# A block-wise triangular inversion kept as a product, and score matmuls issued in another order

**Trace summary.** The page is one execution under the profiler, slowest core; times in us unless marked ns, Lnnn a source line. Parts: engine busy times, 40 slices in busy tenths (PEclk is TensorE's granted clock), DMA queues, the critical chain, the costliest instruction groups (busy, mean ns, idle before and its releaser), DMA issues.

```text
span 1926.8 us, 25110 instructions
## 1 busy us (share of the span) xinstructions
PE 1837.1 (95%) x10358; PEld 1107.9 (57%) x10358; DVE 1023.1 (53%) x1714; ACT 635.0 (33%) x1052; POOL 364.3 (19%) x294
## 2 busy tenths in 40 slices
PE   6999999999999998999999999999999999999996
PEld 4777877887788776888743333333333333333332
DVE  7456655665652546433554554544545445463557
ACT  5323322332242556111423233232332323323234
POOL 0334323423343322445100000000000000000001
PEclk9999999999999998999999999999999999999999
DMA  8222222222222221553989999999999999999998
GB/s 281 70 66 77 56 67 66 66 66 67 66 75 66 66 66 44 197 165 128 352 337 418 426 427 427 427 426 426 427 428 427 426 426 426 428 426 426 420 426 341
DMA packets 147267, 503.39 MB, mean 261 GB/s; under 512 B 16680, under 2 KB 107048, under 8 KB 117840
## 3 DMA queue, kind: packets, MB, share of 16 engines
q1 hardware_dynamic: 142208, 492.70, 65.0%
q0 software_dynamic: 4944, 9.05, 1.2%
HBM read 496.88 MB, written 13.76 MB: 265 GB/s over the span
## 4 chain that ended last, share of the span: by engine, by line
PE 67%; DMA 22%; DVE 7%; ACT 2%; issue 2%; POOL 0%; SPq 0%; POOLq 0%; DVEq 0%; ACTq 0%
DMA ring<-in_w_up 21%; PE bank L2445 17%; PE bank L2019 10%; PE bank L2020 9%; PE bank L2021 9%; PE bank L2454 4%; PE bank L2418 4%; DVE half L1400 2%; PE bank L2169 1%; PE bank L2160 1%; PE bank L2178 1%; DVE att L1606 1%; DVE sc L1601 1%; DVE sc L1621 1%; PE bank L2474 1%
## 5 line engine op out<-in xcount | busy, mean ns | idle before, releaser
L2445 PE MATMUL bank<-ring,xbT 128*64 128x512 f32 x2048 | 469.4, 601 | 30.4 <-DMA ring<-in_w_up 29.7
L779 POOL TENSOR_TENSOR wlo<-raw,whi 128x512 fp32r<-128x512 f32 x232 | 312.7, 1379 | 524.5 <-ACT whi L909 369.6
L1853 DVE TENSOR_TENSOR r<-r,bank 128x512 f32<-128x512 f32 x464 | 287.5, 682 | 180.9 <-PE bank L2418 180.9
L2445 PEld LDWEIGHTS bank<-ring,xbT 128*64 128x64 f32 x2048 | 145.3, 137 | 306.3 <-issue 303.8
L2019 PE MATMUL bank<-hTh,wlo 128*128 128x512 f32 x704 | 299.3, 425 | 1.4 <-POOL wlo L779 0.8
L2020 PE MATMUL bank<-hTl,whi 128*128 128x512 f32 x704 | 276.8, 393 | 0.0
L2021 PE MATMUL bank<-hTh,whi 128*128 128x512 f32 x704 | 276.2, 392 | 0.0
L2454 PE MATMUL bank<-ring,hidT 128*64 128x512 f32 x976 | 216.3, 595 | 0.5 <-ACT hidT L1201 0.5
L1858 DVE TENSOR_TENSOR yhl<-yw,yhl 64x512 fp32r<-64x512 f32 x120 | 82.7, 690 | 207.6 <-ACT yhl L1223 204.8
L825 POOL DMA_INDIRECT xb<-h_scr,idx_tok x32 | 31.7, 992 | 835.2 <-PE bank L2430 825.6
L909 ACT ACTIVATE whi<-raw 128x2048 fp32r<-128x2048 f32 x50 | 95.6, 1913 | 198.4 <-PE bank L2021 198.4
(11 more groups left out here) (364 smaller groups left out, 2041.2 us busy)
## 6 DMA issues: line engine op xcount, KB each, us to landing
ring<-in_w_down SPq DMA_DIRECT2D x61, 2048.0 KB, 23.6
ring<-in_w_gate SPq DMA_DIRECT2D x59, 2048.0 KB, 25.9
ring<-in_w_up SPq DMA_DIRECT2D x59, 2048.0 KB, 21.4
raw<-in_w_in SPq DMA_DIRECT2D x44, 1024.0 KB, 5.7
raw<-in_w_o SPq DMA_DIRECT2D x16, 1024.0 KB, 5.1
ring<-in_w_gate SPq DMA_DIRECT2D x10, 1024.0 KB, 10.9
ring<-in_w_up SPq DMA_DIRECT2D x10, 1024.0 KB, 7.5
xt<-in_x SPq DMA_DIRECT2D x4, 1024.0 KB, 8.9
```

Source lines behind the costliest of these rows:

```text
L779: i = pool.tensor_tensor(wlo[sl][:, part, :], raw[sl][:, :].rearrange("p (k n) -> p k n", k=KD)[:, part, :], whi[sl][:, part, :].bitcast(F ...
L1853: dve.tensor_tensor(v, v, comb_bank(q, tt)[:, :], ALU.add).then_inc(comb_done, 1)
L2445: i = mm(GU[SLOTS * h:SLOTS * (h + 1), :], xT_[:, k, :], w[:, at_ * F:(at_ + 1) * F], start=k == 0, stop=k == KD - 1)
```

**Old kernel.**

| | us |
|---|---|
| median of 3 runs | 1930.67 |
| lowest, highest | 1928.47, 1933.01 |
| span of the profiled execution | 1926.8 |
| TensorE busy in it | 1837.1 (95%) |
| VectorE busy | 1023.1 (53%) |
| ScalarE busy | 635.0 (33%) |
| TensorE busy from 366 to 431 us (one head) | 64.87 of 65.00 |
| TensorE busy from 680 to 720 us (attention) | 39.77 of 40 |

**Computes.**

```python
# delta-rule heads: chunks of 64 tokens, 8 heads
L = jnp.where(strict, jnp.einsum('nbhik,nbhjk->nbhij', kb, kc) * decay, 0.0)
sol = triangular_solve(L + eye, rhs, left_side=True, lower=True, unit_diagonal=True)
u, w = sol[..., :dv], sol[..., dv:]
# ... a scan over the chunks with u and w

# sliding-window attention: 16 query heads of width 64, 4 key heads
s = jnp.einsum('bnqhgd,bnkhd->bhgnqk', qc, kb) * (d ** -0.5)
s = jnp.where(valid, s - slopes * dist, -jnp.inf)
p = softmax(concatenate([s, sink], -1))[..., :-1]
```

**Patch.** Instead of X and its transpose, the kernel keeps Z = L X in one PSUM bank and its transpose in another and lets both accumulate there over the levels; VectorE makes a masked, negated copy of Z and a plain copy of the transpose per level. X is formed once at the end, as I - Z. All six levels now run on both diagonal blocks in two groups of matmuls, followed by one feed of four, and the corner is a step of its own. The feed ahead of the inversion is 10 instead of 14. GpSimd selects the strict lower triangle for L in a pass of its own. VectorE's level 0 is gone. Score matmuls alternate between the row halves (r = 0, 1) within a token tile.

```diff
@@ -102,9 +101,7 @@
     for l in range(LEVELS):
         b = 1 << l
         m = (i // (2 * b) == j // (2 * b)) & (i % (2 * b) >= b) & (j % (2 * b) < b)
-        k[:, K_MASK + l * H:K_MASK + (l + 1) * H] = np.concatenate([m[:H, :H], m[H:, H:]])
-        if l == 0:
-            k[:, K_M1T:K_M1T + H] = np.concatenate([m.T[:H, :H], m.T[H:, H:]])
+        k[:, K_MASK + l * H:K_MASK + (l + 1) * H] = (1.0 if l == 0 else -1.0) * np.concatenate([m[:H, :H], m[H:, H:]])
     a = np.zeros((P, J_END), np.float32)
     key = np.arange(2 * P)[None, :] - P
     seen = (key // CHUNK >= i // CHUNK - 1) & (key // CHUNK <= i // CHUNK)
@@ -200,8 +197,8 @@
             T[n] = at("gd_" + n, o, [P, S])
             o += 2 * KB
         x64 = at("x64", ATT + 2 * KB * names.index("X"), [P, TT, H])
-        xt64 = at("xt64", ATT + 2 * KB * names.index("X") + KB, [P, TT, H])
-        a64 = at("a64", ATT + 2 * KB * names.index("A"), [P, TT, H])
+        zt64 = at("zt64", ATT + 2 * KB * names.index("X") + KB, [P, TT, H])
+        a64 = [at(f"a64_{i}", ATT + 2 * KB * names.index("A") + KB * i, [P, TT, H]) for i in range(2)]
         vn = at("vn", o, [P, P]); o += 512
         rr = at("rr", o, [P, P]); o += 512
         st = at("st", o, [P, P]); o += 512
@@ -792,7 +787,9 @@
             def iteration(it, gdn=True, last=False):
                 if gdn:
                     pool.wait_ge(dec_exp, it)
-                    ed = T["Ed"][:, :].rearrange("p (c i) -> p c i", c=TT)
+                    ed, es = (T[name][:, :].rearrange("p (c i) -> p c i", c=TT) for name in ("Ed", "LT"))
+                    pool.affine_select(out=es, in_=ed, compare_op=ALU.is_ge, fill=0.0, base=-1,
+                                       pattern=[[0, TT], [-1, P]], channel_multiplier=1).then_inc(dec, 1)
                     pool.affine_select(out=ed, in_=ed, compare_op=ALU.is_ge, fill=0.0, base=0,
                                        pattern=[[0, TT], [-1, P]], channel_multiplier=1).then_inc(dec, 1)
                 for j in range(0 if gdn else 1, 4):
@@ -1450,30 +1447,25 @@
                 dve.wait_ge(kn_step, nth(n, KN, 3))
 
             def gdn1(n):
-                dve.wait_ge(dec, n)
+                dve.wait_ge(dec, nth(n, 2, 0))
                 dve.wait_ge(gram_qk, nth(n, 2, 0))
                 for c in range(TT):
                     i = dve.scalar_tensor_tensor(out=tiles("L")[:, c, :], in0=B0[:, c * P:(c + 1) * P],
-                                                 scalar=kn[:, K_L, c:c + 1], in1=tiles("Ed")[:, c, :],
+                                                 scalar=kn[:, K_L, c:c + 1], in1=tiles("LT")[:, c, :],
                                                  op0=ALU.mult, op1=ALU.mult)
                 i.then_inc(LA_done, 1)
                 dve.wait_ge(gram_qk, 2 * n)
                 dve.wait_ge(gc_row, n)
+                dve.wait_ge(dec, 2 * n)
                 dve.tensor_tensor(T["A"][:, :], B1[:, :], T["Ed"][:, :], ALU.mult).then_inc(LA_done, 1)
                 dve.wait_ge(LA_done, nth(n, 2, 0))
                 for h in range(2):
                     i = dve.tensor_tensor(x64[HALVES[h], :, :], diag("L", h), mask(0, HALVES[h]), ALU.mult)
                 i.then_inc(x_init, 1)
-                dve.wait_ge(x_init, nth(n, 4, 0))
+                dve.wait_ge(x_init, nth(n, 2, 0))
                 dve.tensor_tensor(x64[:, :, :], wide(K_ID64), x64[:, :, :], ALU.subtract).then_inc(x_init, 1)
 
             def values(n):
-                dve.wait_ge(tr_done, nth(n, 2, 0))
-                for h in range(2):
-                    i = dve.tensor_tensor(xt64[HALVES[h], :, :], diag("LT", h), wide(K_M1T, HALVES[h]), ALU.mult)
-                i.then_inc(x_init, 1)
-                dve.wait_ge(x_init, nth(n, 4, 2))
-                dve.tensor_tensor(xt64[:, :, :], wide(K_ID64), xt64[:, :, :], ALU.subtract).then_inc(x_init, 1)
                 dve.wait_ge(kn_root, n)
                 dve.reciprocal(kn[:, K_V, :], kn[:, K_V, :]).then_inc(kn_step, 1)
                 dve.wait_ge(kn_step, nth(n, KN, 4))
@@ -1486,27 +1478,26 @@
                                          op0=ALU.mult, op1=ALU.mult).then_inc(q_sq, 1)
 
             def level(l, n):
-                dve.wait_ge(lx, nth(n, LEVELS, l))
-                if l == 0:
+                dve.wait_ge(z_ps, nth(n, LEVELS + 1, l - 1))
+                if l == 1:
                     dve.wait_ge(tr_ps, nth(n, 4, 2))
-                if l < LEVELS - 1:
-                    dve.tensor_tensor(a64[:, :, :], ps64(B0), mask(l + 1), ALU.mult).then_inc(am, 1)
-                    dve.wait_ge(xa, nth(n, LEVELS - 1, l))
-                    if l:
-                        dve.wait_ge(xu, nth(n, LEVELS - 1, l - 1))
-                    used = HALVES[0] if l == LEVELS - 2 else slice(0, P)
-                    dve.tensor_tensor(x64[used, :, :], x64[used, :, :], ps64(B1, used), ALU.subtract).then_inc(xu, 1)
-                else:
-                    dve.tensor_copy(a64[HALVES[1], :, :], ps64(B0, HALVES[1])).then_inc(am, 1)
-                dve.wait_ge(xat, nth(n, LEVELS, l))
-                if l < LEVELS - 2:
-                    dve.tensor_tensor(xt64[:, :, :], xt64[:, :, :], ps64(B2), ALU.subtract).then_inc(xtu, 1)
-                elif l == LEVELS - 2:
-                    for h in range(2):
-                        i = dve.tensor_tensor(diag("XT", h), xt64[HALVES[h], :, :], ps64(B2, HALVES[h]), ALU.subtract)
-                    i.then_inc(xtu, 1)
-                else:
-                    dve.tensor_scalar(tiles("XT")[HALVES[0], :, HALVES[1]], ps64(B2, HALVES[0]), -1.0, None, ALU.mult).then_inc(xtu, 1)
+                dve.tensor_tensor(a64[l % 2][:, :, :], ps64(B1), mask(l), ALU.mult).then_inc(a_done, 1)
+                dve.wait_ge(zt_ps, nth(n, LEVELS + 1, l - 1))
+                dve.tensor_copy(zt64[:, :, :], ps64(B2)).then_inc(zt_done, 1)
+
+            def inverse_blocks(n):
+                dve.wait_ge(z_ps, nth(n, LEVELS + 1, LEVELS - 1))
+                dve.tensor_tensor(x64[HALVES[0], :, :], wide(K_ID64, HALVES[0]), ps64(B1, HALVES[0]), ALU.subtract).then_inc(x_done, 1)
+                dve.wait_ge(zt_ps, nth(n, LEVELS + 1, LEVELS - 1))
+                for h in range(2):
+                    i = dve.tensor_tensor(diag("XT", h), wide(K_ID64, HALVES[h]), ps64(B2, HALVES[h]), ALU.subtract)
+                i.then_inc(zt_done, 1)
+
+            def inverse_corner(n):
+                dve.wait_ge(z_ps, (LEVELS + 1) * n)
+                dve.tensor_copy(a64[0][HALVES[1], :, :], ps64(B0, HALVES[1])).then_inc(a_done, 1)
+                dve.wait_ge(zt_ps, (LEVELS + 1) * n)
+                dve.tensor_scalar(tiles("XT")[HALVES[0], :, HALVES[1]], ps64(B0, HALVES[0]), -1.0, None, ALU.mult).then_inc(zt_done, 1)
 
             def scan(n, between):
                 for c in range(TT):
@@ -1547,14 +1538,14 @@
                     values(it)
                 if not last:
                     conv(it, 0)
-                if gdn:
-                    level(0, it)
-                    level(1, it)
-                for l in range(2, LEVELS):
+                for l in range(1, LEVELS):
                     if gdn:
                         level(l, it)
-                    if not last:
+                    if not last and l > 1:
                         conv(it, 1, [l - 2])
+                if gdn:
+                    inverse_blocks(it)
+                    inverse_corner(it)
                 if not last:
                     decay_columns(it + 1)
 
@@ -1597,7 +1588,7 @@
                 if r == 0 and u < UNITS - 1:
                     W(dve, pt_ps, 4 * u)
                 for tp in range(2):
-                    dve.wait_ge(sc_ps, 4 * u + (2 * r + tp + 1))
+                    dve.wait_ge(sc_ps, 4 * u + (2 * tp + r + 1))
                     dve.scalar_tensor_tensor(out=sc_of(u)[:, r, tp, :, :], in0=dist[:, tp:tp + 2, :],
                                              scalar=sl[:, 0, 2 * j + r:2 * j + r + 1],
                                              in1=score_bank(u, r, tp)[:, :].rearrange("p (a b) -> p a b", a=2),
@@ -2142,46 +2133,43 @@
                 for c in range(TT):
                     i = pe.transpose(BS[:, c * P:(c + 1) * P], ch("v", c), ident)
                 i.then_inc(tr_ps, 1)
-                feed(14)
+                feed(10)
 
                 pe.wait_ge(tr_done, 2 * n)
-                pe.wait_ge(x_init, 4 * n)
+                pe.wait_ge(x_init, 2 * n)
                 for l in range(LEVELS):
                     if l:
-                        pe.wait_ge(xu, nth(n, LEVELS - 1, l - 1))
-                    last = l == LEVELS - 1
-                    if last:
-                        for c in range(TT):
-                            i = mm(B0[HALVES[1], c * H:(c + 1) * H], ch("LT", c)[HALVES[0], HALVES[1]], x64[HALVES[0], c, :],
-                                   start=True, stop=True)
-                    else:
-                        for c in range(TT):
-                            for r in HALVES:
```

(73 more changed lines are left out.)

**Effect.** Slower: a run takes 1.2% more time than it did.

| | before | after |
|---|---|---|
| median, us | 1931.84 (4 runs, 1928.47 to 1934.01) | 1954.96 (4 runs, 1953.29 to 1956.74) |
| ratio | | 1.0124, 95% interval 1.0112 to 1.0136 |
| span of the profiled execution | 1926.8 | 1955.1 |
| one head, from output norm to output norm | 65.0 to 65.2 | 68.1 to 68.2 |
| the last head, counted the same way | 64.40 | 61.54 |

The change makes the kernel 23 us slower. The page's first lines of after: TensorE executes fewer matmuls and is busy 12 us less, in a span that is 28 us longer.

A forecast was written before the change was run, and what follows sets the result against it. TensorE was taken to set the pace in the delta-rule heads, any new wait being lost at once. Seven heads 2 us longer and the last 2.8 shorter gave +11 us, scores 0: 1941.5 us, range 1933 to 1949.

The forecast's parts named there:

- The direction: Whole kernel: slower by over 0.2% given 0.82, within 0.2% 0.08, faster by over 0.2% 0.10.
- the two waits: Inversion in seven heads: TensorE idle 1.4 us ahead of level 1 and 3.4 us ahead of level 3, together 4.8.
- the case that both waits are hidden: Heads: strips complete sooner against VectorE than placed, the 22 us come through, 1908 us; faster by over 0.2% given 0.10.
- What TensorE saves: Inversion: fewer groups of small matmuls and feed re-entries, 2.8 us less a head, 22 us in eight heads.
- 4.8, less 2.8: 2 us longer in seven heads: Delta-rule heads: TensorE's new idle time less its saved work, with the last head 2.8 us shorter: +11 us.
- The scores: Attention's score matmuls: TensorE time saved becomes waiting, 0, at most -4 us, +3 if the row halves do not overlap.

**Why the prediction was wrong.**

**The direction and the two waits were right, the size was half, and the price of a wait was wrong.** I forecast 11 us more (1941.5, range 1933 to 1949) and the kernel took 23 us more. The main cause of the slowdown is that in seven of the eight heads TensorE now waits twice for VectorE, 1.44 and 3.08 us, and that the longer wait also halves TensorE's clock for 3.4 us, which costs 1.5 us more. With everything else of the change left in and only the projection steps moved back, fourteen ahead of the inversion instead of ten, both waits vanished and the kernel took 1912.96 us, a ratio of 0.9917 to the kernel before; the forecast had 1908 for the case that both waits are hidden.

**What TensorE saves: right.** The forecast was 2.8 us a head from fewer groups of small matmuls and fewer re-entries into the feed. The last head, which has no taps to wait for, went from 64.40 to 61.54 us, 2.9 less; without waits the other heads take 61.92 instead of 65.0 to 65.2.

**The two waits: right in place and cause.** The forecast was 1.4 us ahead of level 1, behind the four taps, and 3.4 ahead of level 3, behind the tap on strip two. The trace has 1.44 and 3.08. The 3.4 was also a slip in the sum: its own terms, 2.5 us of ScalarE's copies, 1.1 of the tap and 0.9 of VectorE's two copies, less 1.4 of TensorE's work, make 3.1, as measured. The reason is VectorE's program order: with ten projection steps ahead of the inversion in place of fourteen, strip two ends two steps behind level 2, and level 3 wants two copies that VectorE makes only behind the first tap on that strip. With each tap on strip two moved one level later the long wait was gone, and the kernel took 1923.67 us.

**The step that failed: "4.8, less 2.8: 2 us longer in seven heads".** It counted a wait of TensorE at its own length. The forecast has no term for what an idle TensorE does to the clock. A head went from 65.0 to 68.14 us, not to 67.0. In one head of the changed kernel the granted clock was 1.00 up to the end of the long wait, 0.50 from 467 to 470 us, and matmuls of 0.23 us apart were then 0.43 apart. Filling that wait with twelve matmuls that nobody needs brought the head from 68.14 to 66.62 us and the kernel to 1938.22 (10.6 of these 16.7 us are the seven heads, 4.7 the entry of the experts, below), so it is idleness that costs the 1.5 us and not the wait for VectorE as such; the short wait alone left the clock at 1.00. The Trainium skill, "TensorE: Matmul & The Clock Gate", section "What's actually happening", says that the array's clock passes through a gate that is set by how busy TensorE has been recently, with throttled as the default state; the trace agrees (0.50 behind the idle stretch, 1.00 again after 4.2 us of matmuls).

Seven times 1.52 us are 10.6 us. In the profiles the stretch up to the last head's norm became 19.7 us longer where the forecast said 11. The low clock covers more than that gap of 8.5; against it stand a long wait 0.3 us a head shorter and a saving 0.3 us a head larger than forecast. The rest of the missing time lies behind the heads (below).

| a head, us | |
|---|---|
| kernel before | 65.0 to 65.2 |
| no wait (fourteen steps ahead of the inversion) | 61.92 |
| short wait only (taps on strip two one level later) | 63.45 |
| both waits, the long one filled with matmuls | 66.62 |
| both waits, as changed | 68.14 |

**The scores: right within its range.** The forecast was 0, at most -4, +3 without overlap. The halves overlap (2.00 us a unit, 2.96 before), and the new order alone took 1930.58 us, a ratio of 1.0002: the chain over VectorE and ScalarE sets a unit's length. The Trainium skill, same page, section "Part 3: Packing small matmuls — row/col tiling", says that matmuls in different row groups run at the same time; the trace agrees that they overlap; here the time fell by a third and not by half.

**Two terms behind the heads were not in the forecast.** The end of attention, from the scores of the last unit but one to the output projection, takes 27.7 us in place of 26.1 in the profiled execution. The low clock that both kernels have there lasts 20.5 us instead of 10.2. Neither the new score order alone nor the changed kernel with fourteen steps ahead of the inversion shows it (26.1 us each), so that order does not do it by itself, and why the clock stays low for longer is open. And at the entry of the experts TensorE stands for 5.17 us behind the first transposes, with no releaser in the profile, where the kernel before stands for 0.44. This wait stood in the three profiles with the changed kernel's program length (5.17, 5.31 and 5.47 us), and in none of the two that differ from it only by filler matmuls. In each of the three a transfer of the instruction queue begins within the wait, 2.6 us before its end, and in none of the other four profiles does one lie in the same stretch of 5 us ahead of the first expert matmul. That speaks for instructions that are fetched late, by the layout of the program, but it was not isolated and its cause stays open. In the profiles these terms make the sum: 19.7 us up to the last head's norm (4.2 by the first head's norm, 18.4 in the next six heads, -2.9 in the last), 1.7 from there to the output projection, 5.6 to the first expert matmul, 1.2 behind it, 28.3 in all. The medians differ by 23.1, as the profiled execution of the kernel before lay 3.4 under its median and that of the changed kernel 1.8 above it.

**What to carry to other kernels.**

Where one engine sets the pace and another one runs two jobs in a fixed order, a shorter chain can be slower: place each piece against the moment when its neighbour's input is there, and count the pieces of work ahead of and between the levels again after every change of their number. A new wait of TensorE is to be priced with the clock behind it; here 1.4 us cost 1.5, and 3.1 us cost 4.7. Of the 3.1 us ScalarE's copy of the next weights, which it makes ahead of the strip's copy, holds 1.9; the two copies in the other order were not tried. Overlapping matmuls pays only where TensorE, and not the chain behind it, sets the length of the unit.

**What the runs showed of the hardware.**

- After a TensorE wait of 3.08 us the granted clock fell to 0.50 in each of the seven heads of the changed kernel and stayed there for 3.4 us; after waits of 1.44 us it stayed at 1.00 in all seven heads. It is not strict: in the profile with fillers at the end of attention the same wait of 3.08 us left the clock at 1.00 in the fourth head, which was 1.6 us shorter, and in the first head the clock stayed low for 6.9 us.
- More matmuls made the kernel faster: 84 useless ones, 12 in each of seven heads, took 1.5 us off each of the seven.
- Two score matmuls on the two row halves overlap, but not fully: 16 records in 2.00 us in place of 2.96. The eight quadrant matmuls of a level's first group take 0.61 us, as long as the four of the corner (0.60).
